# A hybrid layer: gates of the recurrence as 64-row tiles of the array, first taps on VectorE, a copy on GpSimd

## Chip, cores and metric

The kernel runs on all 8 cores of one Trainium2 chip. The metric is the device time in microseconds of the slowest core, the median over several executions.

## What is computed

One decoder layer over 2048 tokens of 1024 channels, in float32. Cut to what matters here:

```python
u = rmsnorm(x, pre_mix_gain)
rg_x, rg_gate, ml_q, ml_k, ml_v, ml_o, ml_i, ml_f = split(u @ w_in)
xc = causal_conv4(rg_x)                                  # 4 taps, per channel
xb = xc.reshape(..., 8, 64)                              # 8 blocks of 64 channels
r = sigmoid(einsum("bsgi,gij->bsgj", xb, gate_r_w) + gate_r_b)
i = sigmoid(einsum("bsgi,gij->bsgj", xb, gate_i_w) + gate_i_b)
log_a = -8 * r * softplus(-lam)
h_rg = scan(exp(log_a), sqrt(-expm1(2 * log_a)) * (i * xc))
q, k = split(silu(causal_conv4(concat(ml_q, ml_k))))
h_ml = mlstm_chunkwise(q, k, v, log_i, log_f)            # 4 heads of 128
x = x + rmsnorm(concat(rmsnorm(h_rg * gelu(rg_gate)), headnorm(sigmoid(ml_o) * h_ml)) @ w_out)
x = x + rmsnorm(square(relu(rmsnorm(x) @ w_up)) @ w_down)
```

## The kernel before

Each core owns 256 tokens of the output and goes through the 8 tiles of 256 tokens that end with its own (`NT` = 8, `TS` = 256); tiles before the sequence's start are masked. The last tile is its own (`OWN` = 7). There is no exchange between cores. After the tiles come q, the output gates, the scores, the output projection and the MLP, for the own tokens only.

Every product is made of three matmuls in fp32r: each operand is split into a high and a low part, and high by high, high by low and low by high are summed in PSUM (`three`, line 409). High parts are made by a copy to fp32r, low parts by a subtraction.

In a tile TensorE computes six projections ("jobs", three PSUM banks in turn): 0 and 1 are the x of the recurrence, 2 and 3 the keys, 4 and 5 the values. Its order is written out in lines 747 to 777: between the jobs stand the small products of the state and the gates. `recurrence_gates(t, g)` (line 552) computes both gates of one group g of 128 channels, two blocks of 64: the weights of the two blocks stand on the diagonal of a 128x128 matrix, with zeros beside them. A gate takes three matmuls of 256 columns; the two gates of a group go into the halves of one PSUM bank (`ri_ps[g % 2]`). Four groups make 24 matmuls a tile. `keys_to_tokens(t, p)` (line 565, its transposes L573) transposes the gated keys `tk` of pair p and waits for `k_silu`.

VectorE (lines 1750 to 1805) takes a projection out of PSUM times the inverse norm into `xbuf` (`convolve`, L1305, after the copy of four columns of history, L1301). `taps(t, pair)` (line 1309) then adds three taps of the convolution onto the first, each a `SCALAR_TENSOR_TENSOR` of 128x256 (L1323) for each of the pair's two groups. Pairs 0 and 1 are the recurrence's x (`xc`), 2 and 3 the keys (`kc`). For x the last tap is computed twice, once into `xc_hi` as fp32r, and the low part `xc_lo` is subtracted right behind it (L1341). Later in the tile come `gated_input` (L1442, L1447), `k_silu` (L1347, which writes `tk`), the weights of the keys, the values and the scan.

ScalarE (lines 947 to 993) makes the first tap of each pair (`first_tap`, L880: scale and bias per channel), the squares and high parts of the next tile, the two tanhs of each group out of PSUM (L922, L924), the decay and its square (L927 to L932), and tanh of the keys.

`xc_hi` lies in the memory of `tr` and `xc_lo` in that of `ti`, so a tile's high part can be written only when VectorE and TensorE are done with the former contents. GpSimd splits the gate weights at the start (L402, L404) and does nothing else. SyncE issues all DMAs.

Of the kernel before, what the change touches and what calls it, by code (L numbers as in the profile page):

```python
# [16 lines left out]
F32 = mybir.dt.float32  # L17
F32R = mybir.dt.float32r
# [5 lines left out]
P = 128  # L24
# [9 lines left out]
NG = 4  # L34
# [60 lines left out]
def build(nc, a, out):  # L95
    with ExitStack() as ctx:
# [22 lines left out]
        region("gate_hi", 2 * NG * P * 4)  # L119
        region("gate_lo", 2 * NG * P * 4)  # L120
# [87 lines left out]
        halves = [slice(i * HALF, (i + 1) * HALF) for i in range(2)]  # L208

# [105 lines left out]
        with nc.Block() as block:  # L315
# [91 lines left out]
            @block.tensor
            def _(pe):
# [338 lines left out]
                for t in range(1, NT):  # L747
# [9 lines left out]
                    recurrence_gates(t, 1)  # L757
# [5 lines left out]
                    recurrence_gates(t, 2)  # L763
                    recurrence_gates(t, 3)
# [44 lines left out]
            def _(act):  # L809
# [56 lines left out]
                def first_tap(t, pair):  # L866

                    act.wait_ge(sem("proj_taken"), t * JOBS + pair + 1)
                    act.wait_ge(sem("front_made"), 4 * t + pair + 1)
                    dst, w, b = (xc, "rg_w", "rg_b") if pair < 2 else (kc, "k_w", "k_b")  # L870
                    p = pair % 2
                    if t:
                        if pair < 2:
                            act.wait_ge(sem("ix_made"), 2 * t - 1 + p)
                            act.wait_ge(sem("ri_mm"), NG * t - 2 + 2 * p)
                        else:
                            act.wait_ge(sem("k_silu"), 2 * t - 1 + p)
                    for j in range(2):
                        g = 2 * p + j
                        nc.scalar.activation(dst[:, p, j, :], xbuf[:, pair, j, 1:1 + TS], ACT.Identity, scale=col(w, g),  # L880
                                             bias=col(b, g)).then_inc(sem("tap0_x" if pair < 2 else "tap0_k"), 1)

# [30 lines left out]
                def recurrence(t, g):  # L913
# [1069 lines left out]
```

## Time and profile before

| | |
|---|---|
| median of 3 runs | 648.57 us (647.81 to 680.49) |
| the profiled execution | 647.98 us |
| its span, slowest core (core 2) | 646.1 us |
| spans of the eight cores | 641.3 to 646.1 us |
| mean granted TensorE clock | 0.979 to 0.982 of full speed |
| TensorE busy | 609.0 us, 94% |
| VectorE, ScalarE, GpSimd busy | 489.3, 355.4, 3.6 us |

The span runs from the first to the last instruction of one core; the execution's own time is 1.9 us longer. In the rows below L12 is line 12 of the kernel, `out<-in` are tile names, `128x256` partitions by elements. Idle time in front of an instruction stands in brackets, with what ended it. A row with x4 at its end holds four instructions that follow each other; its duration runs from the first one's start to the last one's end. Neighbours on VectorE overlap by some 0.08 us. A float32 matmul of the program (not fp32r) stands in the trace as two passes.

### The profile page before, as it was taken

To read this page: it belongs to the slowest core of one execution; us is meant where nothing else is said; L and a number is where in the kernel's file an instruction comes from. 1 tells how busy PE (TensorE), PEld (TensorE's weight loads), DVE (VectorE), ACT (ScalarE), POOL (GpSimd) and SP (SyncE) were. 2 spreads that over 40 slices of the span, in tenths; PEclk is the share of its full clock that TensorE was granted. 3 is DMA by queue.
4 is the path that set the end of the run, shared out by engine and by line. 5 is a ranking of instruction groups with operands and counts; after the bars stand their busy time and mean duration, and the time that the engine had idled before them with its cause. 6 is when DMAs were issued, how large, how long until landed. Compare 5 with 4: busy or idle time off the path is not lost.

```text
span 646.1 us, 10608 instructions; the slowest of 8 cores (641.3 to 646.1 us)
## 1 busy us (share of the span) xinstructions
PE 609.0 (94%) x3903; PEld 544.1 (84%) x3903; DVE 489.3 (76%) x1128; ACT 355.4 (55%) x659; POOL 3.6 (1%) x6
## 2 busy tenths in 40 slices
PE   3778899999999999999999999699899999999995
PEld 3677799998998999989989979588788888888884
DVE  3698879597797795977987989788976666666664
ACT  4577538447366373482662886675455445554432
POOL 0200000000000000000000000000000000000000
PEclk9979799999999999999999999899999999999999
DMA  8932111011110110110015222347365555555511
GB/s 216 341 125 96 67 66 67 1 67 66 55 53 26 66 68 1 66 67 1 2 37 192 68 64 69 129 150 267 125 240 170 183 194 180 190 194 196 194 68 65
DMA packets 18635, 72.54 MB, mean 112 GB/s; under 512 B 2580, under 2 KB 2580, under 8 KB 16536
## 3 DMA queue, kind: packets, MB, share of 16 engines
q1 hardware_dynamic: 18584, 71.87, 33.1%
q8 instruction: 31, 0.51, 0.3%
q14 instruction: 20, 0.16, 0.1%
HBM read 70.81 MB, written 1.05 MB: 111 GB/s over the span
## 4 chain that ended last, share of the span: by engine, by line
PE 82%; DVE 11%; issue 2%; DMA 2%; ACT 2%; SPq 1%; DVEq 0%; ACTq 0%
PE ps L412 58%; PE ps L709 8%; PE ps L710 4%; PE ps L520 2%; PE ps L587 2%; DMA first_raw<-w_in 2%; PE ps L470 1%; PE ps L573 1%; DVE wo_lo L1272 1%; DVE qc L1512 1%; DVE wv_lo L1272 1%; DVE kc L1323 1%; PE ps L507 1%; PE ps L650 1%; DVE rstd_diag L1291 1%
## 5 line engine op out<-in xcount | busy, mean ns | idle before, releaser
L709 PE MATMUL ps<-v_hl,up_hi 128*128 128x512 f32 x240 | 85.7, 397 | 0.0
L1128 ACT ACTIVATE up_hi<-late_raw 128x1024 fp32r<-128x1024 f32 x32 | 34.0, 1061 | 70.7 <-PE ps L412 68.8
L710 PE MATMUL ps<-v_hl,up_lo 128*128 128x256 f32 x240 | 67.3, 280 | 0.0
L412 PE MATMUL ps<-x_hi,wx_hi 128*128 128x256 f32 x224 | 64.3, 287 | 0.0
L412 PE MATMUL ps<-x_lo,wx_hi 128*128 128x256 f32 x224 | 63.0, 281 | 0.0
L412 PE MATMUL ps<-x_lo,wk_hi 128*128 128x256 f32 x224 | 62.9, 281 | 0.0
L412 PE MATMUL ps<-x_hi,wx_lo 128*128 128x256 f32 x224 | 62.8, 280 | 0.0
L412 PE MATMUL ps<-x_hi,wk_hi 128*128 128x256 f32 x224 | 62.8, 280 | 0.0
L412 PE MATMUL ps<-x_hi,wk_lo 128*128 128x256 f32 x224 | 62.6, 280 | 0.0
L1693 DVE TENSOR_TENSOR ff_lo<-ff_sq,ff_hi 128x256 fp32r<-128x256 f32 x32 | 13.6, 425 | 56.3 <-ACT ff_hi L1150 56.2
L880 ACT ACTIVATE xc<-xbuf,par 128x256 f32<-128x256 f32 x32 | 17.5, 594 | 68.7 <-DVE xbuf L1305 68.7
L709 PEld LDWEIGHTS ps<-v_hl,up_hi 128*128 128x128 f32 x240 | 45.1, 188 | 10.8
L412 PE MATMUL ps<-dn_hi,ff_hi 128*128 128x512 f32 x128 | 50.9, 398 | 0.9 <-DVE ff_lo L1693 0.9
L412 PE MATMUL ps<-wv_hi,x_hi 128*128 128x512 f32 x128 | 51.5, 402 | 0.0
L412 PE MATMUL ps<-wv_lo,x_hi 128*128 128x512 f32 x128 | 50.5, 394 | 0.0
L412 PE MATMUL ps<-dn_hi,ff_lo 128*128 128x512 f32 x128 | 50.3, 393 | 0.0
L412 PE MATMUL ps<-wv_hi,x_lo 128*128 128x512 f32 x128 | 50.2, 392 | 0.0
L412 PE MATMUL ps<-dn_lo,ff_hi 128*128 128x512 f32 x128 | 50.0, 391 | 0.0
L710 PEld LDWEIGHTS ps<-v_hl,up_lo 128*128 128x128 f32 x240 | 45.3, 189 | 1.1
L412 PEld LDWEIGHTS ps<-x_hi,wx_hi 128*128 128x128 f32 x224 | 42.4, 189 | 0.2
L1305 DVE TENSOR_TENSOR xbuf<-ps,rstd_bc 128x512 f32<-128x512 f32 x32 | 22.1, 691 | 27.0 <-issue 24.5
L412 PEld LDWEIGHTS ps<-x_lo,wx_hi 128*128 128x128 f32 x224 | 42.4, 189 | 0.0
(314 smaller groups left out, 1708.8 us busy)
## 6 DMA issues: line engine op xcount, KB each, us to landing
late_raw<-w_up SPq DMA_DIRECT2D x32, 512.0 KB, 3.6
late_raw<-w_down SPq DMA_DIRECT2D x32, 512.0 KB, 4.7
x_tok<-xt SPq DMA_DIRECT2D x8, 1024.0 KB, 5.6
x_raw<-xw SPq DMA_DIRECT2D x7, 1040.0 KB, 4.8
first_raw<-w_in SPq DMA_DIRECT2D x12, 512.0 KB, 8.5
late_raw<-w_in SPq DMA_DIRECT2D x9, 512.0 KB, 4.0
late_raw<-w_out SPq DMA_DIRECT2D x8, 512.0 KB, 4.6
g_raw<-w_in SPq DMA_DIRECT2D x3, 512.0 KB, 9.0
```

Of the source, the lines that this page charges most:

```text
L412: ins = nc.tensor.matmul(out_, w, x, start=(start and z == 0), stop=(stop and z == len(pairs) - 1))
L470: ins = nc.tensor.matmul(at_, w, x, start=(c == 0 and z == 0 and blk % 2 == 0), stop=(c == KT - 1 and z == 2), skip_group_check=True)
L507: ins = nc.tensor.matmul(bc_ps[:, c * P:(c + 1) * P], ones, diag_at[:, c, :], start=True, stop=True)
L520: ins = nc.tensor.matmul(grow_ps, wif[:, k, :], x[b][:, k, HIST:], start=(k == 0 and z == 0), stop=(k == KT - 1 and z == 1))
L587: ins = nc.tensor.matmul(st_ps[:, j * HE:(j + 1) * HE], ktok[:, p, c, j, :], vk[:, t % 2, c, 2 * p + j, :], start=(c == 0), stop=(c == NCH ...
L709: nc.tensor.matmul(bank, up_hi[f % RING][:, c, :], v_hl[:, c, :], start=(c == 0), stop=False)
L710: ins = nc.tensor.matmul(bank[:, 0:TS], up_lo[f % RING][:, c, :], v_hl[:, c, 0:TS], start=False, stop=(c == KT - 1))
L880: nc.scalar.activation(dst[:, p, j, :], xbuf[:, pair, j, 1:1 + TS], ACT.Identity, scale=col(w, g), bias=col(b, g)).then_inc(sem("tap0_x" i ...
L1128: nc.scalar.activation(up_hi[f % RING][:], raw_slot(i)[:].rearrange("p (k n) -> p k n", n=P), ACT.Copy).then_inc(sem("up_high"), 1)
L1272: ins = nc.vector.scalar_tensor_tensor(out=lo[:, j, :], in0=raw_of(i)[:, j, :], scalar=gain_of(i, j), in1=hi[:, j, :].bitcast(F32), op0=AL ...
L1305: nc.vector.tensor_tensor(xbuf[:, pair, :, HIST:], unit[n % 3].rearrange("p (j n) -> p j n", j=2), rstd_bc[:, t % 2, HIST:].unsqueeze(1).b ...
L1693: nc.vector.tensor_tensor(ff_lo[f % 3][:], ff_sq[f % 2][:], ff_hi[f % 3][:].bitcast(F32), ALU.subtract).then_inc(sem("ff_lo"), 1)
```

## The change

The two gates of a group no longer use a block-diagonal 128x128 matrix. Each block of 64 channels is one matmul on 64 rows of the array: its 128 weight columns are the block's r weights and its i weights side by side (swapped in the odd block), and its 256 results of both gates go into a PSUM bank of its own, `ri_ps[block]`. `recurrence_gates(t, p)` now does the two groups of a pair in one call, 12 matmuls, alternating between the two halves of the rows, with one signal at its end. The gate weights and their DMA are half as large. ScalarE's tanhs become four of 64 partitions per group, for both groups of a pair ahead of the decays. The i bias is rolled by 64 partitions to match.

The first tap of every pair moves from ScalarE to VectorE, as a `tensor_scalar` with multiply and add. The last tap of x is computed once. Its high part is a copy of both groups (128x512) by GpSimd, and the low part one subtraction of 128x512 by VectorE, later in its order.

```diff
-        gate_hi = at("gate_hi", "gate_hi", [P, 2, NG, P], F32R)
+        gate_hi = at("gate_hi", "gate_hi", [P, NG, P], F32R)
+        blocks_of_64 = (slice(0, P // 2), slice(P // 2, P))
 # GpSimd
                 nc.gpsimd.tensor_tensor(gate_lo[:], gate_raw[:], gate_hi[:].bitcast(F32), ALU.subtract).then_inc(sem("gate_w_split"), 1)
+                for t in range(NT):
+                    for p in range(2):
+                        pool.wait_ge(sem("xc_made"), t * NG + 2 * p + 2)
+                        if t:
+                            pool.wait_ge(sem("t1_made"), 2 * t - 1 + p)
+                            pool.wait_ge(sem("ri_mm"), NG * t - 2 + 2 * p)
+                        nc.gpsimd.tensor_copy(xc_hi[:, p], xc[:, p]).then_inc(sem("xc_high"), 1)
 # TensorE
-                def recurrence_gates(t, g):
-                    n = t * NG + g
-                    if n >= 2:
-                        pe.wait_ge(sem("ri_taken"), n - 1)
+                def recurrence_gates(t, p):
+                    n = t * NG + 2 * p
+                    if n:
+                        pe.wait_ge(sem("ri_taken"), n)
...
-                    pe.wait_ge(sem("xc_split"), n + 1)
-                    xh, xl = xc_hi[:, g // 2, g % 2, :], xc_lo[:, g // 2, g % 2, :]
-                    for z in range(2):
-                        hi, lo = gate_hi[:, z, g, :], gate_lo[:, z, g, :]
-                        ins = three(ri_ps[g % 2][:, z * TS:(z + 1) * TS], ((hi, xh), (hi, xl), (lo, xh)), True, True)
-                    ins.then_inc(sem("ri_mm"), 1)
+                    pe.wait_ge(sem("xc_split"), n + 2)
+                    for j in range(2):
+                        for z, (w, x) in enumerate(((gate_hi, xc_hi), (gate_hi, xc_lo), (gate_lo, xc_hi))):
+                            for block in range(2):
+                                rows = blocks_of_64[block]
+                                ins = nc.tensor.matmul(ri_ps[block][:, j * TS:(j + 1) * TS], w[rows, 2 * p + j, :], x[rows, p, j, :],
+                                                       start=(z == 0), stop=(z == 2))
+                    ins.then_inc(sem("ri_mm"), 2)
 # ScalarE: first_tap(t, pair) is gone; per group
-                    nc.scalar.activation(tr[:, p, j, :], ri_ps[j][:, 0:TS], ACT.Tanh, scale=0.5, bias=half_rb[:, g:g + 1]
-                                         ).then_inc(sem("tr_made"), 1)
-                    nc.scalar.activation(ti[:, p, j, :], ri_ps[j][:, TS:], ACT.Tanh, scale=0.5, bias=half_ib[:, g:g + 1]
-                                         ).then_inc(sem("ri_taken"), 1)
+                    nc.scalar.activation(tr[even, p, j, :], ri_ps[0][even, cols], ACT.Tanh, scale=0.5, bias=half_rb[even, g:g + 1])
+                    nc.scalar.activation(tr[odd, p, j, :], ri_ps[1][odd, cols], ACT.Tanh, scale=0.5, bias=half_rb[odd, g:g + 1]
+                                         ).then_inc(sem("tr_made"), 1)
+                    nc.scalar.activation(ti[even, p, j, :], ri_ps[0][odd, cols], ACT.Tanh, scale=0.5, bias=half_ib[odd, g:g + 1])
+                    nc.scalar.activation(ti[odd, p, j, :], ri_ps[1][even, cols], ACT.Tanh, scale=0.5, bias=half_ib[even, g:g + 1]
+                                         ).then_inc(sem("ri_taken"), 1)
 # VectorE, taps(t, pair)
-                    for i in (1, 2, 3):
+                    for i in range(4):
                         for j in range(2):
                             g = 2 * p + j
-                            if i == 1:
-                                dve.wait_ge(sem(tap0), t * NG + g + 1)
+                            window = xbuf[:, pair, j, 1 + i:1 + i + TS]
+                            if i == 0:
+                                ins = nc.vector.tensor_scalar(dst[:, p, j, :], window, col(w, g), col(b, g), ALU.mult, ALU.add)
...
-                            if i == 3 and pair < 2:
-
-                                tap(xc_hi[:, p, j, :])
...
+                def low_of_xc(t, p):
+                    dve.wait_ge(sem("xc_high"), 2 * t + p + 1)
+                    nc.vector.tensor_tensor(xc_lo[:, p], xc[:, p], xc_hi[:, p].bitcast(F32), ALU.subtract).then_inc(sem("xc_split"), 2)
```

`low_of_xc(t, 0)` stands after `forget_gates` (in the first tile after `low_of(7)`), ahead of `taps(t, 1)`; `low_of_xc(t, 1)` after the second `state_update` (in the first tile after `low_of(9)`), ahead of `taps(t, 2)`.

VectorE in tile 1 before, from the last small operation ahead of the first taps (`gi`) to the next projection:

```order
L1361 TENSOR_SCALAR gi<-gs,valid 128x8
L1430 SCALAR_TENSOR_TENSOR state<-state,s_old,ps 128x129 x2
L1323 SCALAR_TENSOR_TENSOR xc<-xbuf,par,xc 128x256 x4
L1323 SCALAR_TENSOR_TENSOR xc_hi<-xbuf,par,xc 128x256
L1323 SCALAR_TENSOR_TENSOR xc<-xbuf,par,xc 128x256
L1323 SCALAR_TENSOR_TENSOR xc_hi<-xbuf,par,xc 128x256
L1323 SCALAR_TENSOR_TENSOR xc<-xbuf,par,xc 128x256
L1341 TENSOR_TENSOR xc_lo<-xc,xc_hi 128x256 x2
L1301 COPY xbuf<-xbuf 128x2x4
L1305 TENSOR_TENSOR xbuf<-ps,rstd_bc 128x2x256
```

And after the change, the same place:

```order
L1361 TENSOR_SCALAR gi<-gs,valid 128x8
L1430 SCALAR_TENSOR_TENSOR state<-state,s_old,ps 128x129 x2
L1328 TENSOR_SCALAR xc<-xbuf,par 128x256 x2
L1331 SCALAR_TENSOR_TENSOR xc<-xbuf,par,xc 128x256 x6
L1300 COPY xbuf<-xbuf 128x2x4
L1304 TENSOR_TENSOR xbuf<-ps,rstd_bc 128x2x256
```

The low part of pair 0 now stands at the end of the forget gates (`lf`), ahead of the second taps:

```order
L1262 TENSOR_SCALAR log_o<-log_o 128x8
L1370 SCALAR_TENSOR_TENSOR lf<-gs,log_o 128x8
L1373 TENSOR_SCALAR lf<-lf,valid 128x8
L1342 TENSOR_TENSOR xc_lo<-xc,xc_hi 128x512
L1328 TENSOR_SCALAR xc<-xbuf,par 128x256 x2
L1331 SCALAR_TENSOR_TENSOR xc<-xbuf,par,xc 128x256 x6
L1300 COPY xbuf<-xbuf 128x2x4
```

Two first taps came in front, the two writes of `xc_hi` are gone, and the low part moved behind the next projection and the forget gates.

TensorE in tile 1 before, from the last product of the states (`ktok`) into the gates of the first pair, which are four times this group of three:

```order
L587 MATMUL ps<-vk,ktok 128x129 x4
L412 MATMUL ps<-xc_hi,gate_hi 128x256
L412 MATMUL ps<-xc_lo,gate_hi 128x256
L412 MATMUL ps<-xc_hi,gate_lo 128x256
L412 MATMUL ps<-xc_hi,gate_hi 128x256
```

And after the change, twice this group of three:

```order
L598 MATMUL ps<-vk,ktok 128x129 x4
L572 MATMUL ps<-xc_hi,gate_hi 128x256 x2
L572 MATMUL ps<-xc_lo,gate_hi 128x256 x2
L572 MATMUL ps<-xc_hi,gate_lo 128x256 x2
L572 MATMUL ps<-xc_hi,gate_hi 128x256 x2
```

The number of matmuls is the same; each two that follow each other now use the same operands' lower and upper 64 rows.

## Rows read from the trace of the kernel before

**Rows 1.** one middle tile: engines, busy us (instructions), PEclk, DMA share, GB/s

```profile
124.00:167.00 43.00, 43.00 (x322) 40.05 (x321) 35.25 (x99) 24.07 (x47) 0.00 (x0) 1.00 0.14 51
```

**Rows 2.** timeline of VectorE in that tile: start us, us, what [idle before]

```profile
126.48 0.69 DVE L1305 TENSOR_TENSOR xbuf<-ps,rstd_bc 128x512 f32<-128x512 f32 x1 [3.27 <-issue]
...
129.43 1.67 DVE L1323 SCALAR_TENSOR_TENSOR xc<-xbuf,par,xc 128x256 f32<-128x256 f32 x4
131.01 0.48 DVE L1323 SCALAR_TENSOR_TENSOR xc_hi<-xbuf,par,xc 128x256 fp32r<-128x256 f32 x1
...
132.59 0.76 DVE L1341 TENSOR_TENSOR xc_lo<-xc,xc_hi 128x256 fp32r<-128x256 f32 x2
133.26 0.17 DVE L1301 COPY xbuf<-xbuf 128x8 f32<-128x8 f32 x1
...
153.20 0.67 DVE L1347 SCALAR_TENSOR_TENSOR tk<-tk,kc 128x512 f32<-128x512 f32 x1
...
169.71 0.69 DVE L1305 TENSOR_TENSOR xbuf<-ps,rstd_bc 128x512 f32<-128x512 f32 x1 [3.27 <-issue]
```

**Rows 3.** timeline of TensorE in that tile: start us, us, what

```profile
140.81 0.28 PE L412 MATMUL ps<-xc_hi,gate_hi 128*128 128x256 f32 x1
...
141.87 0.28 PE L412 MATMUL ps<-x_hi,wk_hi 128*128 128x256 f32 x1
...
154.14 0.40 PE L412 MATMUL ps<-wv_lo,x_hi 128*128 128x512 f32 x1
154.37 0.39 PE L412 MATMUL ps<-wv_hi,x_lo 128*128 128x512 f32 x1
154.69 0.38 PE L550 MATMUL ps<-diag,consts 4*128 4x8 f32 x2
155.01 0.66 PE L573 MATMUL ps<-consts,tk 128*128 128x128 f32 x4
```

**Rows 4.** timeline of TensorE in that tile, small matmuls

```profile
138.99 0.36 PE L536 MATMUL ps<-lf,consts 128*128 128x4 f32 x2
139.29 0.24 PE L539 MATMUL ps<-consts,lf 128*4 128x1 f32 x4
139.46 0.38 PE L587 MATMUL ps<-vk,ktok 128*128 128x129 f32 x1
```

**Rows 5.** VectorE by line: duration ns min/median/max, first and last start

```profile
L1291 DVE TENSOR_SCALAR rstd_diag<-consts,rstds x16: 285/286/2400, 26.4 to 330.0; 128x128 f32<-128x128 f32 x16
...
L1361 DVE TENSOR_SCALAR gi<-gs,valid x8: 285/288/288, 33.7 to 344.6; 128x8 f32<-128x8 f32 x8
...
L1373 DVE TENSOR_SCALAR lf<-lf,valid x8: 231/231/232, 41.6 to 353.1; 128x8 f32<-128x8 f32 x8
```

**Rows 6.** timelines, first tile: VectorE and GpSimd, then VectorE of core 5

```profile
26.42 3.03 DVE L1291 TENSOR_SCALAR rstd_diag<-consts,rstds 128x128 f32<-128x128 f32 x2
29.37 2.73 DVE L1272 SCALAR_TENSOR_TENSOR wk_lo<-first_raw,par,wk_hi 128x512 fp32r<-128x512 f32 x4
...
25.89 1.04 POOL L402 CAST gate_hi<-gate_raw 128x1024 fp32r<-128x1024 f32 x1 [25.45 <-DMA gate_raw<-gate_w]
27.01 2.35 POOL L404 TENSOR_TENSOR gate_lo<-gate_raw,gate_hi 128x1024 fp32r<-128x1024 f32 x1
...
26.25 5.45 DVE L1272 SCALAR_TENSOR_TENSOR wk_lo<-first_raw,par,wk_hi 128x512 fp32r<-128x512 f32 x4 [0.35 <-ACT wk_hi L846]
```

**Rows 7.** timeline of VectorE later in the first tile

```profile
50.59 0.69 DVE L1305 TENSOR_TENSOR xbuf<-ps,rstd_bc 128x512 f32<-128x512 f32 x1 [1.50 <-issue]
...
62.60 2.49 DVE L1323 SCALAR_TENSOR_TENSOR kc<-xbuf,par,kc 128x256 f32<-128x256 f32 x6 [0.58 <-ACT kc L880]
```

**Rows 8.** timeline of VectorE in the last tile

```profile
363.68 0.69 DVE L1305 TENSOR_TENSOR xbuf<-ps,rstd_bc 128x512 f32<-128x512 f32 x1 [0.98 <-DVE xbuf L1301]
...
379.48 0.75 DVE L1419 TENSOR_SCALAR vk<-ps,rstds 128x512 f32<-128x512 f32 x1 [1.43 <-PE ps L412]
```

**Rows 9.** groups of ScalarE by line: busy us, mean ns, idle before

```profile
L922 ACT ACTIVATE tr<-ps,half_rb 128x256 f32<-128x256 f32 x32 | 14.6, 455 | 0.0
```

More of the change, by code:

```diff
@@ L118, in build @@
         region("rstd_bc", 2 * XW * 4)
[L119 to L120 removed]
+        region("gate_hi", NG * P * 4)
+        region("gate_lo", NG * P * 4)
         region("consts", 5 * P * 4)
@@ L864, in copy_rstd @@
                     nc.scalar.activation(rstd_bc[:, t % 2, HIST:], bc_ps, ACT.Copy).then_inc(sem("rstd_copied"), 1)
[L866 to L881, printed above, removed]
                 def tanh_of_k(t, p):
@@ L1310, in taps @@
                     p = pair % 2
[L1311 removed]
+                    dst, w, b, done = ((xc, "rg_w", "rg_b", "xc_made") if pair < 2 else (kc, "k_w", "k_b", "kc_made"))
                     nonlocal steps
                     dve.wait_ge(sem("proj_taken"), t * JOBS + pair + 1)
+                    dve.wait_ge(sem("front_made"), 4 * t + pair + 1)
+                    if t:
+                        if pair < 2:
+                            dve.wait_ge(sem("ix_made"), 2 * t - 1 + p)
+                            dve.wait_ge(sem("ri_mm"), NG * t - 2 + 2 * p)
+                            dve.wait_ge(sem("xc_high"), 2 * t - 1 + p)
+                        else:
+                            dve.wait_ge(sem("tk_made"), 2 * t - 1 + p)
+                            dve.wait_ge(sem("k_silu"), 2 * t - 1 + p)
                     before = [0, 0]
[L1315 removed]
+                    for i in range(4):
                         for j in range(2):
                             g = 2 * p + j
[L1318 to L1319 removed]
+                            window = xbuf[:, pair, j, 1 + i:1 + i + TS]
+                            if i == 0:
+                                ins = nc.vector.tensor_scalar(dst[:, p, j, :], window, col(w, g), col(b, g), ALU.mult, ALU.add)
                             else:
                                 dve.wait_ge(sem("dve_step"), before[j])
[L1322 to L1330 removed]
+                                ins = nc.vector.scalar_tensor_tensor(out=dst[:, p, j, :], in0=window, scalar=col(w, 4 * i + g),
+                                                                     in1=dst[:, p, j, :], op0=ALU.mult, op1=ALU.add)
                             if i == 3 and (pair < 2 or j == 1):
@@ L1336, in taps @@
                                 ins.then_inc(sem("dve_step"), 1)
-                    if pair < 2:
-                        for j in range(2):
-                            dve.wait_ge(sem("xc_made"), t * NG + 2 * p + j + 1)
-                            nc.vector.tensor_tensor(xc_lo[:, p, j, :], xc[:, p, j, :], xc_hi[:, p, j, :].bitcast(F32), ALU.subtract
-                                                    ).then_inc(sem("xc_split"), 1)
+                def low_of_xc(t, p):
+                    dve.wait_ge(sem("xc_high"), 2 * t + p + 1)
+                    nc.vector.tensor_tensor(xc_lo[:, p], xc[:, p], xc_hi[:, p].bitcast(F32), ALU.subtract).then_inc(sem("xc_split"), 2)
                 def k_silu(t, p):
@@ L1946 @@
                           columns(rg_conv_b), columns(np.asarray(ml_conv_b)[:, :512]), columns(np.asarray(ml_conv_b)[:, 512:]),
-                          columns(rg_gate_r_b), columns(rg_gate_i_b), columns(rg_lambda), columns(rg_out_gain),
+                          columns(rg_gate_r_b), np.roll(columns(rg_gate_i_b), P // 2, axis=0), columns(rg_lambda), columns(rg_out_gain),
                           columns(ml_out_gain)], axis=1)
-    gate_w = np.zeros((P, 2, NG, P), f)
+    gate_w = np.zeros((P, NG, P), f)
     for z, m in enumerate((rg_gate_r_w, rg_gate_i_w)):
         for b in range(8):
-            half = 64 * (b % 2)
-            gate_w[half:half + 64, z, b // 2, half:half + 64] = np.asarray(m)[0, b]
+            rows, cols = 64 * (b % 2), 64 * ((b + z) % 2)
+            gate_w[rows:rows + 64, b // 2, cols:cols + 64] = np.asarray(m)[0, b]
     consts, sel = constants()
```

49 lines of the change are left out of this document (23 added, 26 removed).

## Prediction

> **What bounds the kernel now.** I read the busy time of each engine by stretches first, to see which engine has no holes; then the timeline of VectorE and of TensorE in one tile in the middle of the sequence, for the distance between an engine and whoever waits for it; last the first and the last tile, which look different. The steady tile is 43.23 us long (VectorE takes the first projection of a tile at 126.48 and of the next at 169.71 [rows 2]). TensorE is busy for all of 43.00 us of it at the full granted clock, 1.00 or 2.4 GHz; VectorE for 35.25 and ScalarE for 24.07 [rows 1]. So TensorE sets the period. VectorE's free time lies in one place, however: 3.27 us just before the next tile [rows 2]. From the start of the tile to the end of the keys' gate it hardly stops, and there it is only just early enough. It finishes `tk` of the first pair at 153.20 + 0.67 = 153.87 [rows 2], and TensorE begins the transposes that read it (L573) at 155.01 [rows 3]. That is 1.14 us; I use 1.1 for the way of the signal. This distance decides the case.
>
> **TensorE's part.** In the stream of 256-column matmuls one starts every (141.87 - 140.81) / 9 = 0.118 us [rows 3]. The gates have 24 per tile, 2.83 us. They stay 24, but as 12 pairs on different halves of the rows. If a pair takes the time of one, they cost 12 x 0.118 = 1.42 us. The array also has to go in and out of the half-row form twice a tile. No row shows 64-row tiles. The nearest is the matmul with 4 rows: it starts 0.32 us after a 512-column one, where such a one is otherwise followed after 0.23 (154.14 to 154.37), and the next full one starts 0.32 us later for two passes of about 0.11 [rows 3]. That is 0.1 us for each passage, 0.4 per tile; from below it is nothing, from above the whole 0.28 us of a matmul each time, 1.1. With 0.4 TensorE saves 2.83 - 1.42 - 0.4 = 1.0 us per tile and would be ready for the keys at about 154.0.
>
> **VectorE's part.** Gone are the four taps that wrote the result a second time, 4 x 0.395 = 1.58 us (four taps between 129.43 and 131.01 [rows 2]). The low parts were two pairs of 256 columns, (133.26 - 132.59) x 2 = 1.34; now they are two of 512, some 0.60 each by `tk`'s 0.67 less the overlap of neighbours, 1.2 in all: -0.14. New are eight first taps, `TENSOR_SCALAR` with two pointer operands, 128x256. Small ones with two pointers take 0.287, with one 0.231; with one pointer and 128 columns 0.286 [rows 5]. The columns thus cost 0.055 / 120 = 0.46 ns each, and one tap 0.287 + 248 x 0.00046 = 0.40 us long, spaced 0.08 closer like its neighbours: 0.32. From below it is 0.21 (columns free), from above 0.45 (the spacing of the other taps, 0.395, and 0.056 for the second pointer). I take 0.32, since those rows are the same operation: 8 x 0.32 = 2.56. The sum is 2.56 - 1.58 - 0.14 = +0.84 us per tile (from -0.04 to +1.9), all of it ahead of `tk`.
>
> **The two together.** VectorE now finishes `tk` 0.84 us later, 154.7, and TensorE arrives 1.0 us earlier, 154.0; the 1.1 us are used up and TensorE waits 0.7. The period is that of the loop through VectorE: 43.23 - 1.1 + 0.84 = 42.97. Of 1.0 us saved 0.26 remain, in the six tiles 1 to 6: 1.6 us. The last tile has no such transposes; there VectorE waits 0.98 and 1.43 us for TensorE [rows 8], enough for 1.0 earlier and 0.84 more work (1.84 of 2.41), so it gives the whole 1.0.
>
> **ScalarE and GpSimd.** ScalarE loses eight taps and its two tanhs per group become four on half the partitions. If half of the partitions doesn't shorten them (0.455 long [rows 9], about 0.36 apart), that is 8 x 0.36 = 2.9 us more, against eight taps of some 0.5, 4 less: nothing on the path while ScalarE has 19 us free; if it were late, the first gated input of VectorE would wait, and `tk` stands behind it. GpSimd copies 512 columns in about half of the 1.04 us for 1024 [rows 6]. VectorE has the next projection, or 3 us of small operations, between the taps and the low part: 2 us after pair 1, hidden. What GpSimd does to VectorE is another matter, below.
>
> **The first tile.** There VectorE is the bound, so its work counts directly. While GpSimd splits the gate weights (25.89 to 29.36), VectorE's two `rstd_diag` take 3.03 us instead of 0.6; on core 5 four `wk_lo` take 5.45 instead of 2.73 [rows 6]. The gate weights are now half: the split would end near 25.89 + 0.52 + 0.1 + 1.2 = 27.7 and the second `rstd_diag` at 28.0, -1.5 us. The first pair's taps give up two duplicates and the low parts and gain two first taps before the k weights are split: -0.79 - 0.67 + 0.64 = -0.82. Pair 1 lies before a wait of 1.50 us [rows 7] and costs nothing. Its low part now comes behind, +0.60; pairs 2 and 3 have two first taps each, +1.28, and the wait of 0.58 for ScalarE's tap [rows 7] goes. Sum: -1.0 us (0 to -2.4).
>
> **The sum.** -1.0 - 1.6 - 1.0 = -3.6 us. The profiled execution took 647.98 us, so 644.4; its median of the three runs is 0.6 higher, and by it the forecast is **645.0 us**.
>
> **The rivals.**
> *The weight loads don't run side by side.* A pair has two loads of 128 columns. For the row: two passes with 128-column weights and four moving columns take (139.29 - 138.99) / 2 = 0.15 us each, four with 4-column weights (139.46 - 139.29) / 4 = 0.04 [rows 4]. So a load costs 0.11, nearly as much as the 256 moving columns, and if two follow each other a pair takes 0.22 and the tiling gains nothing. 24 x 0.11 + 0.4 = 3.04, 0.2 more than before. With the same 0.2 in tiles 1 to 7 and -1.0 in the first: 649.0 us. Against it: half arrays have lines of their own, and no row shows two loads on different rows. (The Trainium skill, "TensorE: Matmul & The Clock Gate", section "LDWEIGHTS (loading the stationary operand)", puts a load at its columns over 1.2 GHz whatever the number of rows. The trace agrees with its 0.11 us for full rows; by the rule the 24 loads would be an estimated 2.6 us. The skill's "TensorEngine Tiling (Array Packing)", "Key Properties", on the other hand lets different tiles load and multiply in parallel, and has each change of mode drain the engine; by that a pair is 0.118 and the passages dearer than nothing, as in my sum. No run here shows which holds for full-width half-row loads.)
> *The first tap costs as much as the others.* 0.45 each gives +1.9 per tile; the loop is 43.23 - 1.1 + 1.9 = 44.0, +0.8 in six tiles; the first tile loses 6 x 0.13 = 0.8 of its gain, the last a little: 648.6 + 4.8 - 0.2 - 0.7 = 652.5.
> *Slower: GpSimd's copy holds up VectorE.* [rows 6] show it for a `TENSOR_SCALAR` beside a cast: 0.6 us became 3.03. Right behind the last tap stands a `COPY` of the same kind (133.26 [rows 2]), and the cast starts as that tap ends. If VectorE stops at each of the two copies for 0.52, it has 0.84 + 1.04 = 1.9 per tile: 44.0 again, +4.8, the first tile at 0, the last at -0.7: 652.7. It decides as soon as the stop exceeds 0.13 us per copy, what the loop has left. Against it: the `COPY` (0.17) is issued before the tap is complete, and after it comes an operand from PSUM, 0.69 long.
> *VectorE doesn't bind.* With taps of 0.21 TensorE's period 42.23 holds: 7 x 1.0 + 1.0 = 8: 640.6.
>
> **How the numbers follow.** The forecast 0.44, serial loads 0.27, dear taps 0.10, stops by GpSimd 0.11, free taps 0.08. The range takes in the last and both slower cases: 640.5 to 653. About 2% (13 us) is what a measurement of this kernel can tell from no change. No case reaches it: the whole gate stage is 8 x 2.83 us, and half of it gone with the first tile's 2.4 is 14 at the very most; passages at 1.1 us with 0.15 per load would be 8 x 1.9 slower. So within 2%: 0.94, and 0.03 to each side.
>
> **What would show it.** Right: pairs of gate matmuls starting nearly together, 12 steps of 0.12; first taps 0.40 long; TensorE idle about 0.7 us ahead of the transposes of `tk`, L573 before; a period of 43.0; `rstd_diag` in the first tile done by 28. Wrong: gate matmuls evenly 0.11 apart (serial loads) and no wait; taps of 0.53; the `COPY` longer than 0.17 behind the taps (GpSimd); or TensorE waiting somewhere else, for ScalarE's tanhs or for GpSimd's high part, of which this sum knows nothing.

## The result and the profile after

The changed kernel is slightly slower, not 3.6 us faster: the ratio to the kernel before is 1.0042, with a 95% interval of 1.0025 to 1.0058, and the profiled execution took 650.37 us (span 648.5 on its slowest core, 646.1 before). The ratio compares only executions in which no group of cores ran at a lowered clock; four of the six of the changed kernel had such cores, so its plain median, 666.35 us, says nothing of the change, and three kernels of the experiments (e5, e11, e12) had only such executions and stand without a ratio.

Where it went can be read by stages, from VectorE's first take of a projection in each tile (mean of the eight cores). Tile 1 begins at 80.16 us, before at 81.28: -1.1. The six steps from there to the last tile take 262.8 us, before 259.5: +3.2. From the first take of the last tile to its last value multiply (L1419 before) it is 37.75 against 36.84: +0.9, and behind that +0.3, where the cores of one execution differ by up to 1.2 among themselves. The sum is +3.3 us, which is the growth of the mean span, 643.9 to 647.2.

The busy time of the engines in a middle tile of core 6, the counterpart of [rows 1] with the same columns:

```profile
124.00:167.00 43.00, 41.94 (x317) 38.33 (x316) 36.08 (x101) 24.45 (x47) 1.23 (x2) 1.00 0.15 51
```

TensorE is no longer busy throughout: 1.06 us of it are idle. What it is idle for stands in its timeline (the counterpart of [rows 3]):

```profile
131.71 0.28 PE L420 MATMUL ps<-x_hi,wx_lo 128*128 128x256 f32 x1
131.83 0.29 PE L420 MATMUL ps<-x_hi,wk_hi 128*128 128x256 f32 x1
...
138.10 1.16 PE L598 MATMUL ps<-vk,ktok 128*128 128x129 f32 x8
139.19 0.38 PE L572 MATMUL ps<-xc_hi,gate_hi 64*128 64x256 f32 x2
139.41 0.28 PE L572 MATMUL ps<-xc_lo,gate_hi 64*128 64x256 f32 x2
139.53 0.28 PE L572 MATMUL ps<-xc_hi,gate_lo 64*128 64x256 f32 x2
...
139.88 0.28 PE L572 MATMUL ps<-xc_hi,gate_lo 64*128 64x256 f32 x2
140.09 0.39 PE L420 MATMUL ps<-x_hi,wk_hi 128*128 128x256 f32 x1
...
146.95 0.50 PE L420 MATMUL ps<-wv_hi,x_hi 128*128 128x512 f32 x1
147.29 0.39 PE L420 MATMUL ps<-wv_lo,x_hi 128*128 128x512 f32 x1
...
154.16 0.66 PE L584 MATMUL ps<-consts,tk 128*128 128x128 f32 x4 [1.06 <-DVE tk L1347]
```

The gates do run as pairs, both of a pair within one step of 0.12 us, and a call of twelve takes 0.90 us from its first matmul to the job behind it. But the transposes wait 1.06 us for VectorE's `tk`, where 0.7 was forecast. For comparison, the first gates of that tile on the same core before:

```profile
137.52 1.16 PE L587 MATMUL ps<-vk,ktok 128*128 128x129 f32 x8
138.44 0.36 PE L412 MATMUL ps<-xc_hi,gate_hi 128*128 128x256 f32 x1
138.64 0.28 PE L412 MATMUL ps<-xc_lo,gate_hi 128*128 128x256 f32 x1
```

VectorE in the same tile after the change (the counterpart of [rows 2]):

```profile
125.12 0.69 DVE L1304 TENSOR_TENSOR xbuf<-ps,rstd_bc 128x512 f32<-128x512 f32 x1 [2.43 <-issue]
...
128.07 0.73 DVE L1328 TENSOR_SCALAR xc<-xbuf,par 128x256 f32<-128x256 f32 x2
128.71 2.46 DVE L1331 SCALAR_TENSOR_TENSOR xc<-xbuf,par,xc 128x256 f32<-128x256 f32 x6
131.09 0.16 DVE L1300 COPY xbuf<-xbuf 128x8 f32<-128x8 f32 x1
132.08 0.69 DVE L1304 TENSOR_TENSOR xbuf<-ps,rstd_bc 128x512 f32<-128x512 f32 x1 [0.83 <-DVE xbuf L1300]
...
135.68 0.69 DVE L1342 TENSOR_TENSOR xc_lo<-xc,xc_hi 128x512 fp32r<-128x512 f32 x1
136.29 0.73 DVE L1328 TENSOR_SCALAR xc<-xbuf,par 128x256 f32<-128x256 f32 x2
...
153.42 0.68 DVE L1347 SCALAR_TENSOR_TENSOR tk<-tk,kc 128x512 f32<-128x512 f32 x1
...
168.86 0.69 DVE L1304 TENSOR_TENSOR xbuf<-ps,rstd_bc 128x512 f32<-128x512 f32 x1 [2.45 <-issue]
```

Two readings matter. The first taps are what was forecast: two in 0.73, spaced 0.32. And there is a hole of 0.83 us that the kernel before does not have, ahead of the take of projection 1 ("take 1" below). The named releaser is VectorE's own copy, long done; projection 1's last matmul starts at 131.71 and is 0.28 long, and the take begins 0.09 us after it. So take 1 stands 6.96 us after take 0 and `tk` 28.30; before they stood at 7.00 and 26.72. Between take 1 and `tk` VectorE has 1.62 us more to do, not 0.84.

ScalarE's gates in that tile (the counterpart of [rows 9]), then VectorE in the last tile (the counterpart of [rows 8]):

```profile
140.20 0.47 ACT L912 ACTIVATE tr<-ps,half_rb 64x256 f32<-64x256 f32 x1 [8.86 <-PE ps L572]
140.69 0.47 ACT L913 ACTIVATE tr<-ps,half_rb 64x256 f32<-64x256 f32 x1
```

```profile
375.18 1.42 DVE L1271 SCALAR_TENSOR_TENSOR wq_lo<-late_raw,par,wq_hi 128x512 fp32r<-128x512 f32 x2 [1.15 <-ACT wq_hi L853]
380.30 1.41 DVE L1271 SCALAR_TENSOR_TENSOR wg_lo<-g_raw,par,wg_hi 128x512 fp32r<-128x512 f32 x2 [0.68 <-ACT wg_hi L853]
```

The half-partition tanhs follow each other after 0.49 us, not 0.36. In the last tile the high parts of the q weights stand between them on ScalarE, and those of the g weights behind; VectorE now waits 1.15 us for one of the former and 0.68 for the first of the latter, where before it waited for TensorE.

The start of the first tile, VectorE and GpSimd (the counterpart of [rows 6]):

```profile
25.06 0.61 DVE L1290 TENSOR_SCALAR rstd_diag<-consts,rstds 128x128 f32<-128x128 f32 x2
26.02 4.18 DVE L1271 SCALAR_TENSOR_TENSOR wk_lo<-first_raw,par,wk_hi 128x512 fp32r<-128x512 f32 x4 [0.35 <-ACT wk_hi L853]
...
26.02 0.61 POOL L403 CAST gate_hi<-gate_raw 128x512 fp32r<-128x512 f32 x1 [25.57 <-DMA gate_raw<-gate_w]
26.70 1.62 POOL L405 TENSOR_TENSOR gate_lo<-gate_raw,gate_hi 128x512 fp32r<-128x512 f32 x1
```

The split is half as long, and VectorE's four low parts lose 1.45 us beside it here (4.18 against the undisturbed 2.73 of [rows 6]); on core 5, where they took 5.45 us before, they take 4.13.

### The profile page after: what moved, and what is told of

Same layout as the page of the kernel before. It is cut to its first block, busy times and chain, and to the rows that moved or that the text cites. A ratio compares the mean times of both kernels' runs of the same rounds, so it can differ in the third digit from the quotient of the medians.

```text
span 648.5 us, 10636 instructions; the slowest of 8 cores (645.9 to 648.5 us)
## 1 busy us (share of the span) xinstructions
PE 603.0 (93%) x3903; PEld 533.6 (82%) x3903; DVE 494.9 (76%) x1144; ACT 359.1 (55%) x659; POOL 12.3 (2%) x22
## 4 chain that ended last, share of the span: by engine, by line
PE 71%; DVE 18%; ACT 4%; DMA 3%; issue 2%; SPq 1%; DVEq 0%; ACTq 0%
PE ps L420 47%; PE ps L720 8%; PE ps L721 4%; DVE kc L1331 2%; PE ps L528 2%; DMA x_tok<-xt 2%; PE ps L598 2%; DVE x_lo L1278 2%; PE ps L478 1%; PE ps L584 1%; PE ps L572 1%; DMA late_raw<-w_out 1%; DVE wo_lo L1271 1%; DVE kc L1328 1%; DVE xbuf L1304 1%
## 5 line engine op out<-in xcount | busy, mean ns | idle before, releaser
L420 PE MATMUL ps<-wv_hi,x_hi 128*128 128x512 f32 x128 | 52.8, 413 | 0.0
L912 ACT ACTIVATE tr<-ps,half_rb 64x256 f32<-64x256 f32 x32 | 14.9, 466 | 61.7 <-PE ps L572 61.3
L420 PEld LDWEIGHTS ps<-x_hi,wk_hi 128*128 128x128 f32 x224 | 42.1, 188 | 0.9
```

Source lines behind the costliest of these rows:

```text
L420: ins = nc.tensor.matmul(out_, w, x, start=(start and z == 0), stop=(stop and z == len(pairs) - 1))
L912: nc.scalar.activation(tr[even, p, j, :], ri_ps[0][even, cols], ACT.Tanh, scale=0.5, bias=half_rb[even, g:g + 1])
```

## The experiments

The theory so far: a tile is a loop. From take 0, TensorE's pace holds take 1 at 6.96 us or later; from take 1 VectorE works through to `tk`; from `tk` TensorE needs a fixed time to the next take 0. Work of VectorE counts only between take 1 and `tk`, and only beyond what TensorE's own pace allows. Rivals: GpSimd's copy makes the hole; ScalarE is late; the tiles gain nothing on TensorE itself.

This table has, for every kernel that ran, the start of take 1 and of `tk` in us after take 0 (one middle tile), the step from tile to tile, the last tile from its first take to its last value multiply, and the ratio. The second to sixth step of one kernel agree on all eight cores to 0.1 us, those of e5, e11 and e12 too, but for the third of e2 (below). The first of the six is up to 0.4 us longer on some cores, in the kernel before on three of them.

| kernel | take 1 | `tk` | step | last tile | ratio (95%) |
|---|---|---|---|---|---|
| before | 7.00 | 26.72 | 43.23 | 36.84 | 1 |
| changed | 6.96 | 28.30 | 43.75 | 37.75 | 1.0042 (1.0025 to 1.0058) |
| tiles only (e1) | 7.31 | 27.85 | 44.00 | 40.66 | 1.0119 (1.0075 to 1.0162) |
| taps only (e2) | 7.63 | 29.28 | 44.73 | 36.84 | 1.0203 (1.0178 to 1.0227) |
| copy only (e3) | 6.97 | 26.80 | 43.23 | 36.84 | 0.9998 (0.9980 to 1.0016) |
| changed, no tiles (e4) | 6.97 | 28.32 | 43.76 | 36.84 | 1.0054 (1.0033 to 1.0076) |
| high part by ScalarE (e5) | 6.97 | 28.33 | 43.76 | 39.0 | |
| low part of x early (e6) | 9.03 | 28.13 | 43.59 | 37.75 | 1.0025 (1.0014 to 1.0036) |
| tanhs in another order (e7) | 6.96 | 28.31 | 43.76 | 37.87 | one execution, 652.01 us |
| x taps on ScalarE (e8) | 6.96 | 27.68 | 43.12 | 37.74 | 0.9956 (0.9938 to 0.9973) |
| e6 and e8 (e9) | 8.21 | 27.11 | 42.62 | 37.74 | 0.9911 (0.9894 to 0.9929) |
| e9, q weights early (e10) | 8.20 | 27.11 | 42.62 | 36.20 | 0.9879 (0.9860 to 0.9898) |
| e6, high part early too (e11) | 8.84 | 27.95 | 43.40 | 37.73 | |
| e10 without tiles (e12) | 8.21 | 27.42 | 43.23 | 36.84 | |

**Each part of the change alone.** In the kernel before, only the gates, the tanhs and the gate weights are changed (e1); only `taps` (e2); only the high and low part (e3).

```diff
# e1: first_tap stays on ScalarE; in taps both writes of the last tap stay
+   def recurrence_gates(t, p): ...      # 12 half-row matmuls
+   gate_tanhs(t, 0); gate_tanhs(t, 1); decays(t, 0); decays(t, 1)
# e2: full-array gates, both writes of the last tap stay
-   nc.scalar.activation(dst[:, p, j, :], xbuf[:, pair, j, 1:1 + TS], ACT.Identity, ...)
+   nc.vector.tensor_scalar(dst[:, p, j, :], window, col(w, g), col(b, g), ALU.mult, ALU.add)
# e3: full-array gates, first_tap stays on ScalarE
+   nc.gpsimd.tensor_copy(xc_hi[:, p], xc[:, p])
+   low_of_xc(t, 0); low_of_xc(t, 1)     # where the change has them
```

> The kernel before with the row-tiled gates alone: first taps on ScalarE, duplicate last taps and early low parts as before. If TensorE alone sets the tile and VectorE's order has 1.1 us to spare, the step from tile to tile falls from 43.23 to about 42.25 us and the whole to 640 to 642 us. Rival: ScalarE becomes the bound. Its sixteen half-partition tanhs stand 0.49 us apart (7.8 us a tile, before 8 x 0.355 = 2.8), and the first tap of pair 3 and the tanh of k stand behind them: the gates of the first half then end at about 140.9 + 6.8 = 147.8 us of the tile shown, 2.5 us later than before, VectorE waits about 1 us for that tap, and the step is 43.2 us or more; in the last tile VectorE waits 1 to 3 us for the high parts of the weights behind the tanhs. Then the whole is 648 to 654 us.

> The kernel before with the first taps on VectorE alone. All eight (8 x 0.32 = 2.56 us) stand ahead of the k multiply that TensorE waits for, against 1.1 us to spare: step 43.23 + 1.46 = 44.7 us if all of it counts. Rival: VectorE has waits that swallow part of it (for a projection, or for ScalarE's taps, which go away): step 43.2 to 44.2 us. Sum by the first: 648.5 + 6 x 1.46, some 657 us; by the rival under 654.

> The kernel before with the high part copied by GpSimd and one low part for two groups, behind the next projection's take. By the reading that VectorE, relieved of the two duplicate taps of pair 0 (0.8 us), then merely waits for projection 1, an idle of 0.8 us stands ahead of that take, while the low part (0.60 us) is paid behind it; the tile's step stays PE's 43.2 us, since only 1.1 us of slack grows or shrinks: 648 us within 1. Rival: GpSimd's copy of 0.61 us holds VectorE up: no wait on TensorE is found there but VectorE instructions lengthened or late, and the step grows by up to 2 x 0.6 us less the slack, 43.3 us or so.

The tiles alone cost 0.77 us a tile and 3.8 us in the last one. VectorE in a middle tile of e1, what it waits for:

```profile
149.67 2.46 DVE L1350 SCALAR_TENSOR_TENSOR kc<-xbuf,par,kc 128x256 f32<-128x256 f32 x6 [0.76 <-ACT kc L880]
154.36 0.69 DVE L1463 SCALAR_TENSOR_TENSOR ti<-ti,xc 128x512 f32<-128x512 f32 x1 [0.43 <-ACT ti L926]
157.44 0.69 DVE L1468 SCALAR_TENSOR_TENSOR bv<-bv,tr 128x512 f32<-128x512 f32 x1 [2.38 <-ACT bv L941]
```

All three end with ScalarE: the rival of that expectation holds, the half tanhs and the first taps together are too much for ScalarE between the gates and `tk`. `tk` itself, at 27.85, isn't what makes the step of 44.00; the wait of 2.38 us lies behind it, ahead of the second pair's `tk`, and reaches TensorE through VectorE's later work, `rstd_diag` and `vk`:

```profile
153.99 0.66 PE L577 MATMUL ps<-consts,tk 128*128 128x128 f32 x4 [0.28 <-DVE tk L1368]
...
160.37 0.71 PE L508 MATMUL ps<-rstd_diag,consts 128*128 128x128 f32 x4 [0.17 <-DVE rstd_diag L1304]
...
169.38 1.13 PE L591 MATMUL ps<-vk,ktok 128*128 128x129 f32 x8 [0.35 <-issue]
```

So the tiles could not stand without the taps' move; the move pays for the tanhs.

The taps alone cost 1.50 us a tile, by 2.56 of work and the 1.06 us of slack: `tk` comes at 29.28, exactly 2.56 after the 26.72 of before. Here the taps of pair 0 count, too. They push take 1 from 7.00 to 7.63, because before there was no hole ahead of it. (One of the six steps, the third, was 45.0 us on six cores and 46.6 on two. On those two, cores 3 and 6, the granted clock of the step was 0.96, on core 5 it was 1.00 as elsewhere. The 0.3 us that all have lie ahead of take 1, and their cause is open.)

The copy alone changes no step. It takes the duplicate taps away, and the hole appears (VectorE's takes of projections 0, 1 and 3 in e3):

```profile
124.06 0.69 DVE L1322 TENSOR_TENSOR xbuf<-ps,rstd_bc 128x512 f32<-128x512 f32 x1 [3.27 <-issue]
...
131.03 0.69 DVE L1322 TENSOR_TENSOR xbuf<-ps,rstd_bc 128x512 f32<-128x512 f32 x1 [1.46 <-issue]
...
145.36 0.69 DVE L1322 TENSOR_TENSOR xbuf<-ps,rstd_bc 128x512 f32<-128x512 f32 x1 [0.43 <-DVE xbuf L1318]
```

VectorE gives up two taps and two low parts in front of take 1, 0.79 + 0.67 = 1.46 us, and is idle there for just that: take 1 stays at 6.97. Then it pays 0.60 for the low part behind it. This is the mechanism that the prediction lacked. Behind take 1 the copy also takes 0.79 + 0.07 us away, 0.26 net, and the third row shows what becomes of that: take 3 stands 21.30 us after take 0, as in the kernel before (145.84 and 124.54 on core 6), and VectorE idles 0.43 us ahead of it. So take 3 is a second place of this kind.

**The changed kernel without tiles, and without GpSimd's copy.**

```diff
# e4: recurrence_gates, gate_tanhs and gate weights of the kernel before
# e5
-   nc.gpsimd.tensor_copy(xc_hi[:, p], xc[:, p]).then_inc(sem("xc_high"), 1)
+   nc.scalar.activation(xc_hi[:, p], xc[:, p], ACT.Copy).then_inc(sem("xc_high"), 1)
```

> The changed kernel without the row tiles (taps on VectorE and the copy on GpSimd kept, ScalarE's gates in full partitions again). If VectorE sets the middle tiles, TensorE's 1.0 us a tile more only fills its wait of 1.06 us: step 43.75 to 43.85 us, as with tiles. In the last tile ScalarE's waits (1.15 and 0.68 us) go and TensorE's 1.0 us comes back, and the first tile gains nothing from tiles: 650 to 652 us. Rival: if the tiles do carry part of the middle tiles' time, the step is 44.7 us and the whole about 657.

> The changed kernel with the high part of the convolved x made by ScalarE and nothing on GpSimd. If VectorE's idle 0.83 us ahead of take 1 is the wait for projection 1, it stays 0.8 us, the leg from take 1 to the k multiply stays 21.3 us and the step 43.75 us: 650 us. Rival: GpSimd's copy (131.24 to 131.85 us) holds VectorE up there: idle under 0.3 us, step 43.2 us or less, 646 to 647 us.

The middle steps of e4 are those of the changed kernel (43.76, 43.75): the tiles carry nothing there. TensorE's wait ahead of the transposes shrinks from 1.06 to 0.47 us:

```profile
154.82 0.66 PE L581 MATMUL ps<-consts,tk 128*128 128x128 f32 x4 [0.47 <-DVE tk L1343]
```

So the tiles save about 0.6 us of TensorE, all of it given to the wait. In the last tile, where whole tanhs are back, the 36.84 of before returns. In e5 nothing runs on GpSimd behind the start, and take 1 has the same hole (core 4):

```profile
130.80 0.69 DVE L1306 TENSOR_TENSOR xbuf<-ps,rstd_bc 128x512 f32<-128x512 f32 x1 [0.83 <-DVE xbuf L1302]
```

That rules GpSimd out as its cause. (The last tile of e5 is longer, 39.0: VectorE's wait for a high part of the q weights is 2.19 us there, 1.15 in the changed kernel, with ScalarE making the high part of `xc` as well.)

**Filling the hole, or moving work out of the leg behind it.**

```diff
# e6 (VectorE)
                     taps(t, 0)
+                    if 0 < t < OWN:
+                        low_of_x(t + 1)      # was behind taps(t, 2)
                     convolve(t, 1)
# e8 (ScalarE makes the first tap of pairs 0 and 1, as before; VectorE those of 2 and 3)
+                    first_tap(t, 0)
+                    first_tap(t, 1)
# e11 = e6, and e9 = e6 with e8, both with (ScalarE)
+                    if 0 < t < OWN:
+                        high_of_x(t + 1)     # was behind square_tokens
                     square_tokens(t + 1)
```

> The changed kernel with the first taps of the two x pairs back on ScalarE, which is idle then; the k pairs' stay on VectorE. If only work between the take of projection 1 and the k multiply counts, the tap pair of pair 1 (0.64 us) gives the step 43.75 - 0.64 = 43.1 us and that of pair 0 gives nothing: VectorE's idle ahead of take 1 grows from 0.83 to 1.47 us. The whole 646 to 647 us. Rival, that each tap moved off VectorE counts alike: 43.75 - 1.28 = 42.5 us. Second rival, that ScalarE's taps (0.55 us from take to first tap) make VectorE wait: 43.4 us or more.

> The changed kernel with VectorE's low part of the next tile's x (2.23 us, behind the taps of pair 2) moved ahead of the take of projection 1. If VectorE's idle 0.83 us there is a wait for projection 1 that nothing on the path fills, it goes: take 1 at 8.2 us of the tile instead of 6.96, the k multiply at 27.3 to 27.5 instead of 28.30, step 43.75 - 0.83 = 42.9 us in six tiles, the whole 645 to 646 us. Rival: the idle is GpSimd holding VectorE up, or the loop has another member (the next take waits for something else): the step stays at 43.5 us or more.

> The run with the early low part again (all first taps on VectorE), with ScalarE's high part of the next x ahead of its squares, so that the low part has nothing to wait for. In the run without it VectorE stood 0.20 us and the low part took 2.66 us in place of 2.31, and take 1 came at 9.03 us, not 8.2. Expected now: low part 2.3 us long, take 1 at 8.2 to 8.9 us, the step 42.9 to 43.3 us (43.59 without it, 43.75 in the changed kernel). Rival: the low part is slow for another reason (GpSimd's copy beside it, 0.35 us) or ScalarE's half tanhs, late against VectorE's gated input (0.48 us), take the rest: the step stays at 43.4 us or more.

> Both edits together, ScalarE's high part of the next x moved ahead of its squares so that the early low part does not wait. VectorE's leg from take 1 to the k multiply falls to 21.34 - 0.64 - 2.23 = 18.5 us and take 1 comes at 7.6: the multiply at 26.1 us of the tile, before TensorE wants it (26.8). Then TensorE alone sets the step, 43.23 - 1.0 = 42.25 us, and for the first time the row tiles pay: 6 x 1.5 = 9 us less than the changed kernel, some 641 to 642 us. Rival: TensorE is not the bound at 42.25 (weight loads of half rows, a buffer taken too late, the squares or gates on ScalarE): 42.6 us or more, over 643 us.

e8 gives 43.12 where 43.1 was expected: of the 1.28 us taken off VectorE the 0.64 behind take 1 count, and the hole grows to 1.46. Its median is 645.5 us.

e6 missed its number, 42.9: the step is 43.59. The low part now waited for its own input (VectorE, then GpSimd, in e6):

```profile
131.51 2.66 DVE L1278 TENSOR_TENSOR x_lo<-x_raw,x_hi 128x2080 fp32r<-128x2080 f32 x1 [0.20 <-ACT x_hi L837]
134.09 0.16 DVE L1300 COPY xbuf<-xbuf 128x8 f32<-128x8 f32 x1
...
131.37 0.62 POOL L412 CAST xc_hi<-xc 128x512 fp32r<-128x512 f32 x1 [32.65 <-DVE xc L1331]
```

It also took 2.66 us in place of 2.31. GpSimd's cast had begun 0.14 us ahead of it and ended 0.48 after its start, and this time it is the cast that has its usual length.

With that wait gone in e11 the step is 43.40, and 0.5 us are still missing. VectorE, then GpSimd, in e11 (core 4):

```profile
130.92 2.32 DVE L1278 TENSOR_TENSOR x_lo<-x_raw,x_hi 128x2080 fp32r<-128x2080 f32 x1
133.16 0.59 DVE L1300 COPY xbuf<-xbuf 128x8 f32<-128x8 f32 x1
133.79 0.69 DVE L1304 TENSOR_TENSOR xbuf<-ps,rstd_bc 128x512 f32<-128x512 f32 x1
...
131.06 2.66 POOL L412 CAST xc_hi<-xc 128x512 fp32r<-128x512 f32 x1 [32.64 <-DVE xc L1331]
```

Here the subtraction is the first to start. GpSimd's cast, 0.61 us long elsewhere, is asked for while it runs and ends only 0.5 us behind it; VectorE's `COPY` of 8 elements takes 0.59 instead of 0.16, until 0.03 us after the cast has ended. The three lengths are the same to 0.01 us in the middle tiles 1 to 6 of cores 4 and 6, and the `COPY` ends 0.02 or 0.03 us after the cast each time. That is the mechanism of the prediction's slower rival, read from the rows; no run takes GpSimd away from e11. It did not happen in the middle tiles of the changed kernel, where the cast meets the hole or an instruction with an operand in PSUM, and appeared as soon as the hole was filled. The sum closes: taps end at 5.97, low part to 8.2, `COPY` and take at 8.84, 19.11 us from there to `tk` at 27.95, and 15.44 to the next tile: 43.39.

The last term is the firmest number of the study. Step less start of `tk` is 15.44 or 15.45 us in the changed kernel, e2, e4, e5, e6, e8 and e11: whenever `tk` is last, the tile is `tk` + 15.44. In e1, where later waits follow, it is 16.15. Without tiles TensorE alone needs 43.23 (before, e3, e12).

e9 reaches 42.62, not 42.25. No wait is left on TensorE, so 42.62 is its own time with tiles, 0.61 less than 43.23. The number is the rival's, but TensorE is the bound after all; its saving had been overestimated. `tk` comes at 27.11, not 26.1. Take 1 is late for e11's reason (8.2 in place of 7.6, the `COPY` 0.60 long), and the leg from there is 18.90, not 18.5, since VectorE again idles ahead of take 3 (core 3):

```profile
142.25 0.69 DVE L1324 TENSOR_TENSOR xbuf<-ps,rstd_bc 128x512 f32<-128x512 f32 x1 [0.47 <-DVE xbuf L1320]
```

**The last tile, and the tiles' worth where TensorE is the bound.**

```diff
# e10 = e9, and (ScalarE, last tile)
                     if own:
-                        high_of_w(PREFIX_W)              # the other three between the gates
+                        for i in range(4):
+                            high_of_w(PREFIX_W + i)
                     gate_tanhs(t, 0)
# e12 = e10 with recurrence_gates, gate_tanhs and gate weights of the kernel before
```

> The one before with ScalarE's high parts of the q weights made in the last tile ahead of the gates, in ScalarE's idle 6.5 us, and not between the half-partition tanhs. If it was those that made VectorE wait 1.15 and 0.68 us there, both waits go and the last tile takes 1 to 2 us less than in the run with both edits alone (37.7 us from its first take to its last value multiply in the changed kernel, 36.84 before): 36 us, and the whole 639 to 641. Rival: the waits move to another place (the g weights, the table load) and the whole gains under 0.5 us.

> The fastest version so far (x taps on ScalarE, early low part, q weights early) without the row tiles. There TensorE sets the step at 42.62 us and nothing on TensorE waits for the k multiply. If tiles are worth what TensorE's timeline says once TensorE is the bound (43.23 - 42.62 = 0.61 us a tile, not the 1.0 predicted), the step is 43.23 us in six tiles and the last tile 36.84: six steps, the last and about the first tile, 8 x 0.61 = 4.9 us more than that version, some 645 to 646 us. Rival: the gain came from VectorE's and ScalarE's relief alone: step 42.6 to 42.9 us, whole under 643 us.

In e10 VectorE's waits for ScalarE are gone from the last tile, which takes 36.20 us: 1.54 less than in e9, and 0.64 less than before, which is the tiles' worth. Its median is 640.86 us, 1.2% under the kernel before and, by the two ratios, 1.6% under the changed one. e12 has 43.23 and 36.84 again: where TensorE is the bound the tiles give 0.61 a tile, no more.

**The tanhs.**

```diff
# e7: these two for both groups of a pair
+   nc.scalar.activation(tr[even, p, j, :], ri_ps[0][even, cols], ACT.Tanh, ...)
+   nc.scalar.activation(ti[odd, p, j, :], ri_ps[1][even, cols], ACT.Tanh, ...)
# then these two for both groups
+   nc.scalar.activation(tr[odd, p, j, :], ri_ps[1][odd, cols], ACT.Tanh, ...)
+   nc.scalar.activation(ti[even, p, j, :], ri_ps[0][odd, cols], ACT.Tanh, ...)
```

> The changed kernel with the eight tanhs of a pair of groups in another order: first the four that read partitions 0 to 63, then the four that read 64 to 127. If the 0.49 us from one half-partition tanh to the next (whole ones 0.36) is the change of input partitions between two instructions, it falls to about 0.36 us for six of eight; if it is the price of a half-partition activation as such, it stays 0.49 us. Step and whole as the changed kernel in either case, since ScalarE is not what ends last in a middle tile.

ScalarE in e7:

```profile
140.52 0.47 ACT L930 ACTIVATE tr<-ps,half_rb 64x256 f32<-64x256 f32 x1 [8.86 <-PE ps L572]
141.00 0.47 ACT L931 ACTIVATE ti<-ps,half_ib 64x256 f32<-64x256 f32 x1
141.49 0.47 ACT L930 ACTIVATE tr<-ps,half_rb 64x256 f32<-64x256 f32 x1
```

The spacing stays 0.48 to 0.49. Putting the tanhs with the same input partitions together does not change it. Why two half-partition activations do not overlap by the 0.1 us of whole ones stays open.

## Why the prediction was wrong

- **"The sum is 2.56 - 1.58 - 0.14 = +0.84 us per tile ..., all of it ahead of `tk`"** is the step that failed. The size is right: VectorE's new, lost and joined operations measure as forecast (0.32 for a tap, 0.60 for a low part). But "ahead of `tk`" is not one stretch. Ahead of take 1 the change takes 0.82 us net away (two duplicate taps and two low parts, 1.46, against two first taps, 0.64), and projection 1 isn't there any earlier: they became the hole of 0.83 us. Behind take 1 stand 1.92 for six first taps, 0.60 for the low part of pair 0, and less 0.07 for that of pair 1 and 0.79 for two duplicate taps: +1.66, measured 1.62. `tk` comes 1.58 later, the slack is 16.51 - 15.44 = 1.07 (step less `tk` before, and where `tk` is last), and 43.23 + 1.58 - 1.07 = 43.74, measured 43.75, in place of 42.97. e3, e5 and e8 show the hole and its cause. In six tiles this is +3.2 instead of -1.6.
- **"With 0.4 TensorE saves 2.83 - 1.42 - 0.4 = 1.0 us per tile"** was mis-sized. The pairing is real, and the rival of serial weight loads is refuted: twelve half-row matmuls in 0.90 us. The four passages, two into the half-row form and two out of it, cost what is left, 1.42 - 0.61 = 0.8 us, twice the estimate. The rows of TensorE above show where. The first gate matmul stood 0.92 us behind the start of the state's products and stands 1.09 behind it now; it is 0.21 from the last pair to the next job, where 0.12 is usual; and that job's first step is 0.34 where its neighbours have 0.23. That is some 0.2 on the way in and 0.2 on the way out. (The first step among the gates, 0.22, is no part of it: it was 0.20 before.) In the middle tiles it decided nothing, since e4 has the same step without tiles. (The Trainium skill, "TensorEngine Tiling (Array Packing)", "Key Properties", lets different tiles load and multiply in parallel and has a change of mode drain the engine; the trace fits both, with 0.12 us a pair and 0.2 a passage.)
- **The tanhs, taken as "about 0.36 apart" on half the partitions too,** are 0.49 apart. ScalarE got 5.0 us a tile more instead of 2.9. In the middle tiles the taps' move made room for it; e1 shows 44.00 without that room.
- **The last tile, "so it gives the whole 1.0",** failed by this. TensorE is 0.6 earlier, as e10 shows, but VectorE waits for ScalarE's weights behind the tanhs: +0.9 instead of -1.0. Without tiles (e4) the +0.9 is gone; with the q weights early (e10) the tile is 0.64 shorter than before. The +0.3 behind the last value multiply is not explained by this: the means of e4 and e10 have it too, +0.3 each, and single cores scatter by more.
- **The first tile** came as forecast, -1.1 for -1.0, though single cores scatter by some 4 us there, so that the agreement may be luck. Its mechanism is seen in the rows: less time lost beside GpSimd's split, on core 5 1.3 us less.
- **The rivals.** Dear taps: refuted, 0.32. GpSimd holding up VectorE: refuted for the middle tiles of the changed kernel (`COPY` 0.16, e5), seen in e6, e9 and e11. Free taps: refuted. None of them was the cause. The time lies inside the stated range, 640.5 to 653, but that is luck: the range was made of the rivals' prices, and what happened is none of them.

## What to carry over

An engine that "finishes just in time" has a slack for each of its waits, not one for the tile. Cut its program at every place where it takes something from the engine that sets the pace, and sum what a change adds and removes leg by leg: what is removed ahead of such a place turns into a wait (take 1 in the changed kernel, take 3 in e3 and e9), what is moved behind it is paid. Then look there for the repair, too: the hole was worth filling with work from the tight leg. An operation split into halves by partitions is twice the operations; price the second half from a row, or as a whole one with nothing overlapped.

## What the hardware showed unexpectedly

- Activations of 64x256 are 0.47 us long and follow each other after 0.49; of 128x256 they are 0.46 long and follow after 0.36 (eight a tile before, sixteen now).
- A cast on GpSimd and a subtraction on VectorE with both operands in SBUF did not run side by side: where the subtraction began first (e11), the cast's record went from 0.61 to 2.66 us and the `COPY` behind the subtraction from 0.16 to 0.59; where the cast began first (e6), it kept its 0.62 and the subtraction went from 2.31 to 2.66. Beside a VectorE instruction with an operand in PSUM (139.50 in the changed kernel) the same cast took 0.62. (The Trainium skill, "SBUF — State Buffer", "SBUF: two separate sides", calls the port pair that VectorE and GpSimd share an exclusive lock, held for the whole instruction by whichever starts first, and wanted by VectorE for operations with two inputs in SBUF or in a mode that uses both port pairs. The traces agree for the subtraction, in both orders: 2.1 us of waiting for GpSimd in e11, 0.35 for VectorE in e6. The `COPY`, which waits 0.43, has one input; that it runs in such a mode no run here shows.)
